# The first block's neighbourhood attention in pairs of heads: one kernel, before and after

## The diff under test

The units are reordered: two heads that share 128 partitions are worked on together, one on each half of the array, so that a step does two units and there are 16 steps of S in place of 32. S and O of the two heads are issued in turn on the two halves. The scores are made negative (gain -0.125, bias negated on GpSimd), so that the row minimum is the bias of the exponential at scale -1, and the negation of the maximum goes. Six row buffers take the place of four, and eight places for turned rows the place of four. All turned rows and all rows of mod are copied by ScalarE. The modulation product comes every second step, seven times as before.

```diff
-    wlast[W_Z], wlast[W_Z + 1] = (s_bias, 31), (s_bias, 32)
+    wlast[W_Z], wlast[W_Z + 1] = (s_bias, 30), (s_bias, 32)
...
+    def na_unit(u):
+        return u // 4, u // 2 % 2, 2 * (u // 4) + u % 2
... TensorE
-        for step in range(35):
...
-                e.matmul(pt[:, :], qT[r0:r0 + 64, c, P * n:P * n + P], kT[r0:r0 + 64, c, :], start=True,
-                         stop=True).then_inc(fullsem(("S", u)))
+        for step in range(19):
+            if step < 16:
+                c, n = step // 2, step % 2
+                pts = [take(e, ("S", 2 * step + z)) for z in range(2)]
...
+                for z, pt in enumerate(pts):
+                    r = slice(64 * z, 64 * z + 64)
+                    e.matmul(pt[:, :], qT[r, c, P * n:P * n + P], kT[r, c, :], start=True,
+                             stop=True).then_inc(fullsem(("S", 2 * step + z)))
+            if 0 <= step - 2 < 16:
+                for u in (2 * step - 4, 2 * step - 3):
+                    pt = take(e, ("T", u))
+                    e.wait_ge(s_div, u + 1)
+                    for i in range(4):
+                        ins = e.transpose(pt[:, P * i:P * i + P], at_[:, u % 6, P * i:P * i + P], ident)
...
                 for kb in range(4):
-                    ins = e.matmul(pt[r0:r0 + 64, P * n:P * n + P], vv[:, kb, 64 * h:64 * h + 64], PT[:, kb, :],
-                                   start=kb == 0, stop=kb == 3)
+                    for z, u in enumerate(us):
+                        ins = e.matmul(pt[64 * z:64 * z + 64, P * n:P * n + P],
+                                       vv[:, kb, 64 * (h + z):64 * (h + z) + 64], turned_[u % 8][:, P * kb:P * kb + P],
+                                       start=kb == 0, stop=kb == 3)
...
-            if step % 4 == 3 and step < 28:
-                due = 17 + step // 4
+            if step % 2 and step < 14:
+                due = 17 + step // 2
                 mod_rows(due)
... VectorE
+                for u in (2 * step, 2 * step + 1):
+                    if u >= 6:
+                        e.wait_ge(*filled(("T", u - 6)))
+                    e.wait_ge(s_bias, u + 1)
+                    e.wait_ge(*filled(("S", u)))
+                    e.tensor_tensor_reduce(at_[:, u % 6, :], bank(("S", u))[:, :], bm[u % 4], 1.0, 3.0e38, ADD, MIN,
+                                           sm[u % 8][:, 1:2]).then_inc(freesem(("S", u)), 1)
-                e.tensor_scalar(st[:, 2:3], st[:, 1:2], -1.0, None, MULT).then_inc(s_mx, 1)
-                e.tensor_copy(pun[u % 4][:, 0:512], bank(("T", u))[:, :]).then_inc(freesem(("T", u)), 1)
... ScalarE
+                    e.wait_ge(*emptied(("S", u)))
+                    e.activation(S, S, ACT.Exp, bias=st[:, 1:2], scale=-1.0, accum_out=st[:, 3:4]).then_inc(s_exp, 1)
+            if 0 <= step - 2 < 16:
+                for u in (2 * step - 4, 2 * step - 3):
+                    if u >= 8:
+                        e.wait_ge(*rows_used("na", u - 8))
+                    e.wait_ge(*filled(("T", u)))
+                    e.copy(turned_[u % 8], bank(("T", u))[:, :]).then_inc(freesem(("T", u)), 1)
+            if step % 2 and step < 14:
+                mod_copy(17 + step // 2)
... GpSimd
-            z = wraw(W_Z + u % 2)[:, u // 2, :]
+            c, n, h = na_unit(u)
+            z = wraw(W_Z + n)[:, h, :]
...
-            e.tensor_tensor(bm[u % 4][:, 0:L].rearrange("p (i k) -> p i k", i=4), zw, maskt, ADD).then_inc(s_bias, 1)
+            e.tensor_tensor(bm[u % 4][:, 0:L].rearrange("p (i k) -> p i k", i=4), maskt, zw, SUB).then_inc(s_bias, 1)
```

More of the change, by code:

```diff
@@ L95, in build @@
     epsc = sb("epsc", [P, 2])
-    pun = [pt_[:, 1536 * (i // 2) + 768 * (i % 2):1536 * (i // 2) + 768 * (i % 2) + 768] for i in range(4)]
     at_ = nc.alloc_sbuf_tensor_at("at", [P, 6, 512], F32, offset=b_wk)
@@ L329, in rows_used @@
         if kind == "na":
-            return filled(("O", u // 4)) if u % 4 == 3 else (s_no, 3 * (u // 4) + u % 4 + 1)
+            return filled(("O", u // 4)) if u // 2 % 2 else (s_no, u // 4 + 1)
         if u >= 8:
             return filled(("ob", (u - 8) // 2))
-        return filled(("oa", u // 4)) if u // 2 % 2 else (s_no, 24 + u // 4 + 1)
+        return filled(("oa", u // 4)) if u // 2 % 2 else (s_no, 8 + u // 4 + 1)
     def mix_unit(u):
@@ L606, in pe @@
         due = None
-        for step in range(35):
[L608 to L613, removed]
+        for step in range(19):
+            if step < 16:
+                c, n = step // 2, step % 2
+                pts = [take(e, ("S", 2 * step + z)) for z in range(2)]
+                if n == 0:
                     e.wait_ge(*emptied(("qk", c)))
@@ L625, in pe @@
-            if 0 <= step - 3:
[L626 to L631, removed]
+                for z, pt in enumerate(pts):
+                    r = slice(64 * z, 64 * z + 64)
+                    e.matmul(pt[:, :], qT[r, c, P * n:P * n + P], kT[r, c, :], start=True,
+                             stop=True).then_inc(fullsem(("S", 2 * step + z)))
@@ new lines, in pe @@
+            if 0 <= step - 2 < 16:
[4 more added lines that the diff above has]
+                        ins = e.transpose(pt[:, P * i:P * i + P], at_[:, u % 6, P * i:P * i + P], ident)
+                    ins.then_inc(fullsem(("T", u)))
+            if 0 <= step - 3:
+                us = 2 * step - 6, 2 * step - 5
+                c, n, h = na_unit(us[0])
+                if n == 0:
+                    if c >= 2:
+                        held.discard(full["O", c - 2][0])
+                    pt = take(e, ("O", c), hold=True)
+                else:
+                    pt = bank(("O", c))
+                for u in us:
+                    e.wait_ge(*emptied(("T", u)))
+                if us[0] == 0:
@@ L634, in pe @@
                             e.wait_ge(*emptied(("vv", i, m)))
-                PT = pun[u % 4].rearrange("p (b q) -> p b q", q=P)
                 for kb in range(4):
-                    ins = e.matmul(pt[r0:r0 + 64, P * n:P * n + P], vv[:, kb, 64 * h:64 * h + 64], PT[:, kb, :],
-                                   start=kb == 0, stop=kb == 3)
[L639 to L643, removed]
+                    for z, u in enumerate(us):
+                        ins = e.matmul(pt[64 * z:64 * z + 64, P * n:P * n + P],
+                                       vv[:, kb, 64 * (h + z):64 * (h + z) + 64], turned_[u % 8][:, P * kb:P * kb + P],
+                                       start=kb == 0, stop=kb == 3)
+                ins.then_inc(fullsem(("O", c)) if n else s_no)
             if due is not None:
@@ L646, in pe @@
                 due = None
-            if step % 4 == 3 and step < 28:
-                due = 17 + step // 4
+            if step % 2 and step < 14:
+                due = 17 + step // 2
                 mod_rows(due)
+        for c in (6, 7):
+            held.discard(full["O", c][0])
         take(e, ("sq", 3), hold=True)
@@ L1195, in dve @@
         norm(2)
-        gq_at = mark(e.tensor_scalar(gq8, col("qg"), 0.125, None, MULT))
+        gq_at = mark(e.tensor_scalar(gq8, col("qg"), -0.125, None, MULT))
         for g in range(16):
@@ L1226, in dve @@
         due = None
[L1227 to L1237, removed]
-                e.tensor_scalar(st[:, 2:3], st[:, 1:2], -1.0, None, MULT).then_inc(s_mx, 1)
[L1239 to L1245, removed]
-                e.tensor_copy(pun[u % 4][:, 0:512], bank(("T", u))[:, :]).then_inc(freesem(("T", u)), 1)
-            if 0 <= step - 3 and step % 4 == 2:
-                c = (step - 3) // 4
+        for step in range(20):
+            if step < 16:
+                for u in (2 * step, 2 * step + 1):
[5 more added lines that the diff above has]
+                                           sm[u % 8][:, 1:2]).then_inc(freesem(("S", u)), 1)
+            if 0 <= step - 1 < 16:
+                for u in (2 * step - 2, 2 * step - 1):
+                    S, st = at_[:, u % 6, :], sm[u % 8]
+                    e.wait_ge(s_exp, u + 1)
+                    at = mark(e.reciprocal(st[:, 4:5], st[:, 3:4]))
+                    e.wait_ge(*at)
+                    e.tensor_scalar(S, S, st[:, 4:5], None, MULT).then_inc(s_div, 1)
+            if step >= 5 and step % 2:
+                c = (step - 5) // 2
                 e.wait_ge(s_ahi, 8 + c + 1)
@@ L1254, in dve @@
                 due = None
[L1255 to L1260, removed]
+            if step % 2 and step < 14:
+                due = 17 + step // 2
+            if step in (2, 4, 6, 8):
+                lo(W_O, step // 2 - 1, step // 2)
         for i in range(2):
@@ L1770, in act @@
                     head_root(15)
[L1773 to L1786, removed]
+        for step in range(20):
+            if step < 16:
+                for u in (2 * step, 2 * step + 1):
+                    S, st = at_[:, u % 6, :], sm[u % 8]
+                    e.wait_ge(*emptied(("S", u)))
+                    e.activation(S, S, ACT.Exp, bias=st[:, 1:2], scale=-1.0, accum_out=st[:, 3:4]).then_inc(s_exp, 1)
```

(13 more changed lines are left out.)

## What the kernel has to compute

```python
s_loc = einsum('bhrqd,bhrikd->bhrqik', qg, kg) * scale + bias     # 4 rows x 64 columns: 256 local keys
s_loc = where(col_mask, s_loc, NEG_INF)
s_ctx = einsum('bhrqd,bhcd->bhrqc', qg, k_c) * scale              # 256 context keys
p = softmax(concatenate([s_loc, s_ctx], -1), -1)
o = einsum(p_loc, vg) + einsum(p_ctx, v_c)                        # then @ odd_w_o
```

## The kernel as it stood

| what | value |
|---|---|
| median of 3 runs | 2328.41 us |
| profiled execution: its own time | 2326.65 us |
| its span | 2324.9 us |
| share of the span that TensorE matmuls are busy | 92% |
| first and last start of a score matmul of the stage (L616) | 749.5 and 852.6 us |
| first and last start of a matmul by v (L637) | 758.5 and 859.5 us |
| window 748 to 805 us: PE, DVE, ACT, POOL busy | 53.76, 36.88, 23.03, 14.67 us |
| window 805 to 865 us: PE, DVE, ACT, POOL busy | 59.52, 38.31, 23.64, 15.36 us |
| granted TensorE clock in the two windows | 0.94 and 1.00 |

### One profiled run, no edit

The page is one execution under the profiler, slowest core; times in us unless marked ns, Lnnn a source line. Parts: engine busy times, 40 slices in busy tenths (PEclk is TensorE's granted clock), DMA queues, the critical chain, the costliest instruction groups (busy, mean ns, idle before and its releaser), DMA issues.

```text
span 2324.9 us, 27020 instructions
## 1 busy us (share of the span) xinstructions
PE 2134.9 (92%) x11534; PEld 1416.6 (61%) x11534; DVE 846.8 (36%) x1505; ACT 567.4 (24%) x935; POOL 71.8 (3%) x118
## 2 busy tenths in 40 slices
PE   6988999999899998999998879998989988989986
PEld 3766888777677568999987843333333333333332
DVE  4344443352584665765455531111111111111113
ACT  3222332332332434543356230000000000000000
POOL 0000000000000130000031000000000000000000
PEclk8999999999999999999999889999999999999998
DMA  9543343422322454545532559999999999999995
GB/s 353 181 145 109 109 144 110 143 90 93 138 98 75 151 170 137 185 150 185 189 120 103 229 205 411 425 428 427 427 427 428 428 428 428 428 427 428 428 427 210
DMA packets 157229, 593.90 MB, mean 255 GB/s; under 512 B 6416, under 2 KB 79120, under 8 KB 132016
## 3 DMA queue, kind: packets, MB, share of 16 engines
q1 hardware_dynamic: 155104, 589.53, 64.1%
q10 hardware_dynamic: 2000, 2.57, 0.4%
HBM read 591.03 MB, written 1.05 MB: 255 GB/s over the span
## 4 chain that ended last, share of the span: by engine, by line
PE 76%; DMA 13%; DVE 6%; ACT 3%; issue 2%; SPq 1%; ACTq 0%; POOL 0%; DVEq 0%; POOLq 0%
PE ps L897 21%; PE ps L279 13%; PE ps L280 13%; PE ps L281 13%; DMA ring<-in_w_up_dram 12%; PE ps L866 3%; PE ps L883 3%; DVE wr L1004 2%; PE ps L382 2%; PE ps L637 1%; PE ps L616 1%; DMA ring<-in_even_w_in_dram 1%; PE ps L623 1%; SPq L2037 1%; PE ps L396 1%
## 5 line engine op out<-in xcount | busy, mean ns | idle before, releaser
L897 PE MATMUL ps<-ring,big 128*64 128x512 f32 x3072 | 693.4, 607 | 81.3 <-DMA ring<-in_w_up_dram 51.5
L897 PEld LDWEIGHTS ps<-ring,big 128*64 128x64 f32 x3072 | 250.5, 140 | 495.4 <-issue 483.8
L279 PE MATMUL ps<-h_hi,wr 128*128 128x512 f32 (+1 forms) x960 | 341.2, 355 | 29.5 <-DVE h_lo L1056 25.2
L1004 DVE TENSOR_TENSOR wr<-ring,wr 128x1024 fp32r<-128x1024 f32 (+1 forms) x248 | 285.5, 1210 | 140.4 <-ACT wr L1611 140.3
L280 PE MATMUL ps<-h_lo,wr 128*128 128x512 f32 (+1 forms) x960 | 333.2, 347 | 0.0
L281 PE MATMUL ps<-h_hi,wr 128*128 128x512 f32 (+1 forms) x960 | 333.0, 347 | 0.0
L1611 ACT CAST wr<-ring 128x1024 fp32r<-128x1024 f32 (+1 forms) x248 | 238.7, 1032 | 125.6 <-PE ps L281 101.6
L279 PEld LDWEIGHTS ps<-h_hi,wr 128*128 128x128 f32 x960 | 185.3, 193 | 61.6 <-issue 34.9
L280 PEld LDWEIGHTS ps<-h_lo,wr 128*128 128x128 f32 x960 | 185.3, 193 | 23.7 <-issue 2.9
L281 PEld LDWEIGHTS ps<-h_hi,wr 128*128 128x128 f32 x960 | 184.9, 193 | 21.8
L1460 DVE TENSOR_SCALAR hT<-ps 128x512 f32<-128x512 f32 x32 | 20.6, 685 | 258.7 <-PE ps L923 258.7
(11 more groups left out here) (294 smaller groups left out, 2641.5 us busy)
## 6 DMA issues: line engine op xcount, KB each, us to landing
ring<-in_w_gate_dram SPq DMA_DIRECT2D x64, 2048.0 KB, 22.2
ring<-in_w_up_dram SPq DMA_DIRECT2D x64, 2048.0 KB, 19.7
ring<-in_w_down_dram SPq DMA_DIRECT2D x64, 2048.0 KB, 22.2
ring<-in_ada_w_dram SPq DMA_DIRECT2D x24, 2048.0 KB, 10.6
ring<-in_ffn_w_up_dram SPq DMA_DIRECT2D x44, 1024.0 KB, 7.6
ring<-in_ffn_w_down_dram SPq DMA_DIRECT2D x16, 1408.0 KB, 6.1
ring<-in_w_in_dram SPq DMA_DIRECT2D x9, 2048.0 KB, 7.9
ring<-in_odd_w_qkv_dram SPq DMA_DIRECT2D x6, 2048.0 KB, 8.1
```

The source lines that it names most:

```text
L279: e.matmul(o, l[0], r[0], start=first, stop=False)
L897: ins = e.matmul(pts[hf][HALF[z], :], lhs[:, k, HALF[z]], wt[:, k % 4, 512 * hf:512 * hf + 512], start=k == 0, stop=False, skip_group_chec ...
L1004: e.tensor_tensor(wr[:, x], ring[:, x], h.bitcast(F32), SUB).then_inc(s_wlo, 1)
```

## On the chip

Faster: a run takes 1.3% less time than it did.

The changed kernel takes 2299.48 us (median of 4 runs, 2296.51 to 2301.83) beside 2327.62 us for the kernel before; the ratio is 0.9868, 95% interval 0.9855 to 0.9882. The medians stand 28.1 us apart.

A forecast was written before the change was run, and what follows sets the result against it. TensorE was taken to bound the stage: about 35 us back from 16 steps, less 2 to 3 for loads and 1 to 3 at the end, net 31 of 2328.4 us. Forecast 2297 us, 8 times in 10 between 2287 and 2308.

The forecast's parts named there:

- TensorE bounds the stage: In the changed stage's two windows, PE is busy 113.3 of 117 us and VectorE 75.2.
- The pair's cost: TensorE's scores, turning and product for two units: 3.3 us in place of 5.5, so 16 steps give back about 35 us.
- What the loads take back: Modulation tiles, asked for after the last product: cycle at least 9.9 us against 9.4 of TensorE, 2 to 3 us lost.
- The softmax at the end: Last pair runs scores, softmax, turning and product alone, two units' work on VectorE each time: 1 to 3 us more.
- VectorE and ScalarE have room: In the stage, VectorE keeps some 57 of its 75 us, under the stage's 77; ScalarE gets about 58.
- The way to the slower side: TensorE's waits on softmax halve its clock: stage 146 us in place of 110, ending at 2364 us; slower 0.02.

## Review

### Why the prediction came out right, and what in it was off

**The main cause.** The change made the kernel 28.1 us faster (2327.6 to 2299.5 us), and 20.8 us of that is TensorE working on two heads at once. With scores, turning and product with v taken one unit at a time, all else of the change kept, the kernel took 2320.3 us. The prediction named this mechanism: TensorE bounds the stage, and a pair of units costs little more than one did. The trace after agrees: the scores of two heads take 1.06 us where one head's took 1.05, and the products with v 1.02 us for two where one took 1.02. The Trainium skill, on its page "TensorEngine Tiling (Array Packing)", section "Theoretical Speedup", gives up to 2x where a small dimension is 64 or less; the measured rows come to 1.98x for the scores and 2.0x for the product with v.

**The pair's cost, 3.3 us in place of 5.5, was forecast too high on both sides.** The 3.3 was scaled from the second block's rows, with 1.2 us for the scores of two heads; it measured 3.1 us. The 5.5 held some of the idle time at the start of the stage: by the steady cycle of the kernel before, 13.59 us with 2.83 us of modulation in it, a pair cost 5.4 us. So 16 steps gave 16 x (5.38 - 3.10) = 36.5 us where 35 were forecast.

**What the loads take back was forecast at 2 to 3 us; it was 8.9 us.** This is the step that was mis-sized. The prediction saw that the next modulation tile is asked for only when the last product is done, and put the cycle of two steps at 9.9 us or more against 9.4 us of TensorE, five times. The trace shows a cycle of 10.25 us, five times, against 9.1 of TensorE: the loads took 8.14 us on average in the chain where 7.7 was assumed, and TensorE's own work was smaller than forecast. The prediction also left out the first load, which alone cost 3.2 us. It is asked for at 758.1 us, 3.8 us behind a load of odd_w_o that lands at about 762 us, takes 10.04 us, and its product starts at 768.3, 12.2 us behind the one before it; with the loads left out that distance is 9.0 us. With the six loads left out the kernel took 2290.3 us and the stage 71.2 us in place of 80.1.

**The softmax at the end, forecast at 1 to 3 us, cost nothing beside before.** Behind the last scores TensorE is idle for 0.39 us in the kernel before (first row) and for 0.17 + 0.35 us in the changed one (timelines of TensorE):

```profile
855.64 0.63 PE L623 MATMUL ps<-konst,wk 128*128 128x128 f32 x4 [0.39 <-DVE wk L1224]
828.88 1.22 PE L627 MATMUL ps<-konst,at 128*128 128x128 f32 x8 [0.17 <-DVE at L1251]
830.46 1.09 PE L646 MATMUL ps<-ring,big 128*64 128x128 f32 x16 [0.35 <-ACT ring L1791]
```

**VectorE and ScalarE have room.** So it was forecast, and so it is: VectorE was busy for 53 us and ScalarE for 51 us of the 80, where 57 and 58 were forecast. (The 77 us that the prediction gave the stage here do not fit its own sum, 110 - 31 = 79; the stage took 80.) Giving VectorE back 15.8 us of copies and negations left the kernel at 2300.8 us, and four row buffers in place of six at 2300.6, neither to be told apart from 2299.5. Both hold for a stage that the loads pace; with the loads left out neither was measured. That these parts of the change gave little of the gain is shown by the kernel that has them all and takes one unit at a time: its steady cycle was 13.46 us beside 13.59.

**What the prediction did not have: the opening.** With one unit at a time the kernel still was 7.3 us faster than before (7.9 beside runs taken together with it). Before, TensorE stood idle for 2.98 us at the start of the stage until the first softmax row was divided, and the rows behind it ran at half speed (granted clock 0.50 from 754.4 to 758.0 us; scores of one unit 2.00 us and not 1.05). The order of the changed kernel puts four units of scores and a modulation product there. Not all of the 7.3 us adds to what the pairs give, as some 2 us of it are units that overlap at the two ends. By the stage of the changed kernel itself: beyond its 16 pairs and seven modulation products it held 4.1 us before (110.0 - 105.9) and, with the loads left out, 1.8 us (71.2 - 69.4), so the ends gave 2.3 us. With the loads in, TensorE waits 1.56 us for the first one; how much of the opening's gain is left there was not measured by itself.

**How near the sum came is in part luck.** By the stage it measured 36.5 us from the pairs, 2.3 from the ends, and 8.9 lost to the loads, which is the 29.9 seen. Forecast were 35, nothing, and 3 to 6 lost to loads and softmax together. The load term was 6 us too small; the softmax term that was not needed, the cheaper pair and the opening made up for most of it: net 31 us forecast, 28.1 measured.

**The way to the slower side, a clock granted at half through the whole stage, did not come.** The granted clock was 1.00 from 768.3 to 834.6 us, although TensorE was idle for 5.7 of the 51.3 us up to 819.6: the waits there are 1.7 us at most. It fell once for a short time, in the opening, and before the wait for the first load, not through it: 0.54 from 762.0 to 765.7 us, behind waits of 0.69 and 0.20 us.

```profile
762.00 1.83 PE L620 MATMUL ps<-big 64*128 64x512 f32 x4
763.76 1.97 PE L627 MATMUL ps<-konst,at 128*128 128x128 f32 x8
```

With the loads left out, the same order with waits of 0.67 and 0.20 us kept the clock at 1.00 (the same rows 1.13 and 1.12 us). The stretch cost nothing here, as TensorE then waited for the load all the same.

**Three of my own expectations fell.** With both products head after head I expected 2325 us and measured 2312.8; with the product by v alone, 2309 and 2302.7. Both times I had taken head after head for no overlap, while the row is 1.51 us for two heads, half-way between 1.02 and 2.04. Only taking the two heads' products apart in the program, with other work between them, removed it. For that kernel I expected 2325 us and measured 2320.3, as the opening was missing from that sum too.

### What to carry to other kernels

When matmuls that fill half of the array bound a stage, put the two halves' matmuls next to each other, alternating; then look at once for what had been hidden behind the time you save. Here a chain of loads into a single slot, each asked for only when the last was used, needed 10.25 us a turn: it was invisible at 13.6 us and the bound at 9.1. Look also at what else is loading when the stage begins: the first turn took 12.2 us. A control that is to remove an overlap must put other work between the two, and its rows must be checked for it. The first few microseconds of a stage, where the pipeline fills, are worth something too: independent work placed there filled an idle stretch of 2.98 us down to 0.7.

### What the runs showed of the hardware

- Two 64-row score matmuls on the two row halves: 1.06 us for both, 1.05 for one. Two heads by v on the two column halves, alternating: 1.02 us for both; head after head: 1.51 us; with other work between: 1.02 us each, 2.04 in all.
- Loads of 2 MB into the slot took 7.7 us to land (median) in the kernel before and 8.4 us in the kernel after. Wider spacing alone does not bring 7.7 back: with one unit at a time the products stood 13.46 us apart, as before, and the median was 8.5. In the changed kernel the longest was the one asked for while another 2 MB load was under way, 10.0 us; no run took that other load away.
- Behind an idle stretch of 2.98 us on TensorE its rows ran at half speed (the 1.2 GHz level in place of 2.4: scores 2.00 us for 1.05) up to about 760 us. Idle time alone does not tell when this comes. Waits of up to 1.7 us inside the steady part left the granted clock at 1.00. With four row buffers a wait of 2.43 us was followed by rows at full speed, and the next one, 2.09 us, by slow ones (scores of two heads 2.01 us; 0.76 from 777 to 784 us). With both products head after head it was 0.72 from 797 to 803 us, though TensorE had been busy without a gap from 764 us on.
- The first scores of the stage started between 749.5 and 754.2 us in the profiled executions of the eight kernels, though the work ahead of them is the same but for one constant. Comparing the length of the stage takes that scatter out.
